# Halving the VectorE products of gathered rows with U for the first two tiles of a PEER layer

### Which function is being tuned?

```python
def block(args):
    xt, et, gt = args                       # 128 tokens, 128 experts each, gates
    u = jnp.take(expert_u, et, axis=0)      # 128 x 128 rows of 1024
    act = jax.nn.gelu(jnp.einsum('tkd,td->tk', u, xt), approximate=False) * gt
    return jnp.einsum('tk,tkd->td', act, jnp.take(expert_v, et, axis=0))
```

### What was edited?

`dot`, which did a slot's product in one instruction of 1024 columns, is taken out, and `dot_halves`, which does it in two of 512 columns with a sum each, takes its name. So the products of tiles 0 and 1 are made in halves as well, and the last slot of each tile is followed by one addition of the two sums. The calls in the loops of tiles 0 and 1 stay as they are.

```diff
                 def dot(t, c, rows=h1c[:, :]):
                     dve.wait_ge(g_u[c % NU], u_arrived(t, c))
-                    ins = nc.vector.tensor_tensor_reduce(out=U[:, c % NU, :], in0=U[:, c % NU, :], in1=rows, scale=1.0,
-                                                         scalar=0.0, op0=ALU.mult, op1=ALU.add, accum_out=dots[:, 0, c:c + 1])
-                    if c == SLOTS - 1:
-                        ins.then_inc(g_dots, 1)
-                    elif c % 2:
-                        ins.then_inc(g_ufree[c // 2 % (NU // 2)], 1)
-
-                def dot_halves(t, c, rows):
-                    dve.wait_ge(g_u[c % NU], u_arrived(t, c))
                     for half in range(2):
                         lo = D // 2 * half
                         ins = nc.vector.tensor_tensor_reduce(out=U[:, c % NU, lo:lo + D // 2], in0=U[:, c % NU, lo:lo + D // 2],
...
-                        dot_halves(t, 2 * half, rows)
-                        dot_halves(t, 2 * half + 1, rows)
+                        dot(t, 2 * half, rows)
+                        dot(t, 2 * half + 1, rows)
```

### Where does the old version spend its time?

How to read it: one execution, slowest core, us unless ns; L and a number is a source line. 1 busy time by engine, 2 the same in 40 slices (tenths; PEclk the granted TensorE clock), 3 DMA queues, 4 the chain that set the end, 5 groups by cost and what they waited for, 6 DMA issues and landing times. The chain is left out here.

```text
span 3829.2 us, 34263 instructions
## 1 busy us (share of the span) xinstructions
PE 2171.5 (57%) x9905; PEld 1095.3 (29%) x9905; DVE 2183.3 (57%) x6452; ACT 380.1 (10%) x697; POOL 2097.6 (55%) x2079
## 2 busy tenths in 40 slices
PE   6999967657646556634654555546653223332355
PEld 4665745224233233212311232114211000100111
DVE  4342577765677777557755775667566654444400
ACT  3321132011010010001000100010000000000000
POOL 0000046746535566656666666656666766666665
PEclk9999989767767767766766677767776655656677
DMA  8423168977858799989999999988999999999998
GB/s 282 132 77 108 47 220 310 340 261 296 328 189 308 287 343 379 398 322 334 346 403 337 330 342 403 374 312 322 410 364 346 355 372 361 349 368 367 350 364 310
DMA packets 400104, 1191.77 MB, mean 311 GB/s; under 512 B 54737, under 2 KB 122658, under 8 KB 397986
## 3 DMA queue, kind: packets, MB, share of 16 engines
q0 software_dynamic: 294912, 1073.87, 74.8%
q1 hardware_dynamic: 39970, 75.68, 5.5%
q10 hardware_dynamic: 65024, 39.89, 3.6%
HBM read 1168.29 MB, written 21.00 MB: 311 GB/s over the span
## 5 line engine op out<-in xcount | busy, mean ns | idle before, releaser
L944 POOL DMA_INDIRECT U<-in_expert_u,eidx x1024 | 1054.6, 1030 | 596.0 <-POOLq L943 309.5
L1326 PE MATMUL bank<-V,ZH 128*32 128x512 f32 x3712 | 710.9, 884 | 921.8 <-DMA V<-in_expert_v,eidxT 760.2
L2085 DVE CUSTOM_DVE_ANT_0 U<-U,h1c 128x512 f32<-128x512 f32 x1368 | 871.7, 689 | 525.4 <-DMA U<-in_expert_u,eidx 437.0
L952 POOL DMA_INDIRECT V<-in_expert_v,eidxT x832 | 843.7, 1014 | 501.1 <-POOLq L950 254.9
L1326 PEld LDWEIGHTS bank<-V,ZH 128*32 128x32 f32 x3712 | 141.8, 142 | 1400.4 <-issue 1397.9
L2074 DVE CUSTOM_DVE_ANT_0 U<-U,h1c 128x1024 f32<-128x1024 f32 x256 | 303.1, 1224 | 61.8 <-DMA U<-in_expert_u,eidx 46.2
L301 PE MATMUL bank<-V,U 128*128 128x387 f32 (+2 forms) x1056 | 315.3, 458 | 12.2 <-PEq L299 12.1
L974 POOL COPY eidx<-eidx_n 128x128 uint32<-128x128 uint32 x8 | 3.4, 428 | 443.3 <-POOLq L973 443.3
L301 PEld LDWEIGHTS bank<-V,U 128*128 128x128 f32 x1056 | 200.9, 193 | 116.8 <-issue 20.2
L1131 PE MATMUL bank<-wq,arena 128*128 128x512 f32 x400 | 193.6, 633 | 27.1 <-PEq L1254 17.7
L1084 PE MATMUL bank<-arena 128*128 128x512 f32 x224 | 130.6, 732 | 39.9 <-PEq L1090 17.4
(11 more groups left out here) (301 smaller groups left out, 2761.3 us busy)
## 6 DMA issues: line engine op xcount, KB each, us to landing
arena<-in_w_out SPq DMA_DIRECT2D x56, 512.0 KB
U<-in_w_in ACTq DMA_DIRECT2D x36, 512.0 KB, 3.9
U<-in_expert_u,eidx POOLq DMA_INDIRECT x1024
V<-in_expert_v,eidxT POOLq DMA_INDIRECT x928
raw<-proj_dram SPq DMA_DIRECT2D x8, 1344.0 KB
wq<-in_w_query SPq DMA_DIRECT2D x4, 2048.0 KB, 15.3
proj_dram<-U ACTq DMA_DIRECT2D x42, 192.0 KB, 1.9
arena<-w_dram SPq DMA_DIRECT2D x6, 1024.0 KB
```

The costliest lines, as they stand in the source:

```text
L944: pool.indirect_dma_start(U[:, c % NU, :], None, expert_u[0], rows(ap=eidx[:, e, c:c + 1], axis=0)).then_inc(g_u[c % NU], 16)
L952: pool.indirect_dma_start(V[:, c % NV, :], None, expert_v[0], rows(ap=eidxT[:, e, token:token + 1], axis=0)).then_inc(g_v[c % NV // 2], 16)
L1326: last = nc.tensor.matmul(acc_ps[NSTEP * j:NSTEP * j + NSTEP, 512 * n:512 * n + 512], Zb[:, at - i:at - i + NSTEP], buf[j][:, 512 * n:512 ...
L2085: ins = nc.vector.tensor_tensor_reduce(out=U[:, c % NU, lo:lo + D // 2], in0=U[:, c % NU, lo:lo + D // 2], in1=rows[:, lo:lo + D // 2], sc ...
```

### How fast was the old version?

| | |
|---|---|
| median of 3 runs | 3824.57 us |
| lowest, highest | 3800.73, 3838.81 us |
| profiled execution, its own time | 3831.05 us |
| its span | 3829.2 us |
| PE, DVE, ACT, POOL busy | 57%, 57%, 10%, 55% of the span |
| mean DMA throughput | 311 GB/s |
| VectorE busy, 600 to 800 us | 139.87 of 200 us |
| DMA engines' share, 600 to 800 us | 0.87 |
| DMA engines' share, 900 to 1000 us | 0.98 |
| q0, the gathers | 1073.87 MB, 74.8% of 16 engines |

### What happened to the run time?

Change in run time: +0.99%.

| | before | after |
|---|---|---|
| median, us (11 runs each) | 3808.91 | 3848.68 |
| lowest, highest, us | 3791.79, 3838.81 | 3836.09, 3870.57 |
| profiled execution: span, us | 3829.2 | 3857.9 |

The ratio is 1.0099, with a 95% interval of 1.007 to 1.0128: slower by 38 us, or 27 to 49. More runs moved the median of before from 3824.57 to 3808.91 us, so the profile of before (3831.05 us) shows one of its slower executions.

The account below looks back on a forecast made before the run. No engine was taken as full: VectorE, GpSimd and the gathers wait for each other round a ring of buffers. About 10 us of cost less 14 us of gain, from 3824.57 us, gave 3820 us, range 3792 to 3848.

Parts of the forecast that it names:

- The added VectorE time: Products of the first two tiles: two half starts add 0.08 us to each of 256 rows, 20 us of VectorE time.
- What of it stays on the path: First two tiles: waits for gathered rows and for TensorE take up part of the 20 us, leaving 8 to 12 us.
- The gain: First two tiles, mostly the first: shorter gather issues free 42 us of GpSimd time, of which a third, about 14 us, counts.
- nothing changes after 1300 us: Rest of the kernel after the second tile's products: claimed to stay as before, with no gain or loss.
- The way to the other side: First two tiles: long gather issues have another cause and the mixing chain passes on all 20 us of VectorE time, giving 3845 us.

### Why was the prediction wrong?

It forecast 3820 us, 4 us faster than before, within 3792 to 3848 us. Measured were 3848.68 against 3808.91 us, slower by 1.0% (0.7 to 1.3%).

**The main cause** is that each row of the first two tiles is now several VectorE instructions instead of one. Most of the loss is not the engine's time for them. With four instructions of 200 columns, which take 1.16 us a row against 1.14 for a whole row, the kernel was 1.05% slower (0.5 to 1.6%), as with the change (1.0%, and 1.1% when timed again). With 40 us of VectorE time added in 32 long instructions it was 0.6% slower, with 20 us added 0.1%, with 20 us taken away 0.3% faster. About half of VectorE's time in this stretch thus reaches the end, which makes some 11 of the change's 38 us (5 to 16). The rest goes with the splitting; by what way is not shown.

**The added VectorE time**, which the prediction put at 20 us, was sized rightly. After the change halves start 0.61 to 0.62 us apart, 1.22 to 1.23 us a row instead of 1.14, hence some 20 us for 256 rows. The Trainium skill, Vector Engine (DVE) Microarchitecture Reference, section "Measured stream behaviour on trn2", gives about 75 ns for a VectorE instruction beside its columns once they overlap. Here the second start costs 0.08 us, and the trace agrees.

**What of it stays on the path**, put at 8 to 12 us, fits the 11 us (5 to 16) from the runs with time added and taken away. Part of it went where the prediction said: VectorE's wait for gathered rows from 498 to 1290 us fell from 46.2 to 17.8 us.

**The gain** is the step that failed. The prediction took the shorter gather issues of GpSimd as worth 14 us. They came (U issues 1156 to 1019 ns, GpSimd 50 us less busy from 498 to 1290 us), but of the 14 us nothing arrived: GpSimd's wait for free U buffers rose from 187.6 to 227.7 us in the same stretch. GpSimd is not what ends last there. It waits for VectorE to free buffers: nearly all of its long waits (27 of 28 before, 29 of 30 after) ended within 0.83 us of the end of a product. The prediction had seen that wait (54.5 us in the first tile) and still counted a third of the relief. Nor are the issues simply held up for the length of one VectorE instruction. The Trainium skill, SBUF — State Buffer, section "Who interferes with whom", has VectorE and GpSimd share a pair of ports, which the one that issues first holds for its whole instruction; a VectorE instruction with two inputs in SBUF, as these products are, stands against a GpSimd instruction that reads SBUF. By that rule a cut at column 64, which leaves 960 columns in one instruction, should leave most of the long issues, if a gather issue is such an instruction. Measured with that cut were 1040 ns against 1156, and 4 issues of 1.8 us and longer against 33 before and none after the change. So the length of one instruction does not by itself explain them.

**The cost that was missing** is the one that splitting has beside VectorE's time; the prediction's sum has no term for it. With two instructions of 474 columns, no slower together than a whole row, the kernel lost 0.3% (0.03 to 0.6%), with four of 200 columns 1.05%. It is seen only by its effect. VectorE's idle time before these products that has no shown cause does not account for it: 12.1 us with four instructions a row, but 10.0 us with whole rows and 20 us of VectorE time added, at a loss of 0.1%, and 3.5 us after the change.

**Where it shows.** The prediction said that nothing changes after 1300 us, the end of the second tile's products. In both profiles of the change these ended 18 us later, 1303.4 instead of 1285.4 us. But with the cut at column 64 and with four instructions a row, both as slow as the change, they ended at 1284.2 and 1278.2 us, no later than in some kernels with whole rows in both tiles (1272.9 to 1286.8 us). What the kernels with a cut second tile have in common lies behind that point: in five of them the rest, the same code, took 2521 to 2534 us, in four with a whole second tile 2501 to 2513, 19 us less on average; between the first profiles of before and after it was 11 us. These are single executions, and no run shows why.

**The way to the other side** that the prediction named, all 20 us passed on and 3845 us, had the right sign and almost the time, and that is luck. It supposed that the long gather issues have another cause than VectorE's long instructions and so would stay, but they got shorter. It started from a median of 3824.57 us that more runs lowered to 3808.91; the loss was 38 us, not 20, and VectorE's time alone does not pass on whole.

**What stays open.** The parts that were measured, some 11 us for VectorE's time and 12 us for two shorter instructions a row, make 23 of the 38 us; their intervals are wide enough to cover the rest, but no run shows that they add up. Every kernel with more instructions a row also had shorter gather issues (1075 ns with two of 474 columns, 986 with four of 200, 1131 to 1156 with whole rows), so the runs do not tell whether it is the number of instructions or an earlier and tighter interleaving of gathers with the other engines' work that costs. The 50 us that only moved into GpSimd's waits speak against the second, but do not rule it out. Splitting either tile alone lost 0.36% (the first) and 0.33% (the second), so both have their part.

### What carries over to other kernels?

As this case shows it, splitting an instruction to relieve another engine pays only if that engine is what the stage waits for. Look at what the relieved engine waits for: if it already stands waiting for the engine whose instructions are split, the relief turns into more of the same wait, and the split's price is all that is left. Price it by the distance between starts, but take that as the lower bound, since here four instructions at nearly the old total cost 1%. And look behind the stage that was changed: with the second tile cut, the unchanged rest of the kernel was longer too.

### What did the runs show of the hardware that was not expected?

- GpSimd's gather issues shorten as soon as a row is cut at all, even at column 64 of 1024: on average 1040 ns there, 1019 with two instructions of 512 columns, 1075 with two of 474 and 986 with four of 200, against 1131 to 1156 in the four kernels with whole rows. Of the issues of 1.8 us and longer, 27 to 34 in each kernel with whole rows, 4 were left with the cut at column 64, 1 with two of 474 columns and none with two of 512 or four of 200.
- 20 us of VectorE time were worth 4 to 10 us at the end, 40 us 22 us (9 to 35), in a stretch where the engine is busy for 544 of 792 us.
- The kernel before, timed 26 times on one chip, took 3754 to 3813 us, and eleven single executions took 2462 to 2520 us from 300 MB to the end. So differences of some 20 us need medians, or several profiles on either side, and not one pair.
